# Moving the SSD mask build and the skip term from ScalarE to VectorE, and an earlier first weight cut

### What does this kernel compute?

```python
u = jnp.concatenate([_layernorm(xc) * (1.0 + sc1c) + sh1c,
                     _layernorm(x) * (1.0 + sc1) + sh1], axis=1)
...
z, xbc, dt, rw, gq, gk, gv, gd, og = _split(u @ w_in, IN_WIDTHS)
...
def _ssd_chunked(x, dt, log_a, bm, cm):      # both directions, chunks of 128, 8 heads of 64
    xdt = x * dt
    acs = jnp.cumsum(log_a, axis=2)
    seg = acs_h[..., :, None] - acs_h[..., None, :]
    lmat = jnp.exp(jnp.where(tril, seg, -jnp.inf))
    scores = jnp.einsum('nclhd,ncshd->nhcls', c_h, b_h) * lmat
    y_diag = jnp.einsum('nhcls,ncshp->nclhp', scores, xdt)
    ...                                      # states carried from chunk to chunk, y_off
y = y + ssd_d.astype(f32)[:, None] * xs
```

### Which lines change?

Three things move. The high cut of the first piece of w_in goes ahead of the last row copy on ScalarE, and its low cut on VectorE ahead of the second modulation; with that the first low part of u follows the second full u. The build of lax goes from ScalarE (eight instructions, one for each head) to one VectorE product with broadcast operands, placed behind the chunk's y and ahead of the state update. The skip term D * x goes from ScalarE (eight instructions, in place in xst) to one VectorE product into yo, for chunks 2 and 3.

```diff
--- before.py
+++ after.py
@@ -504,11 +504,11 @@
                                ACT.Copy).then_inc(*a_uT.inc((t, hf)))
             if n >= 2 and n < 5:
                 row_copy(n - 2)
+        in_hi(act, 0)
         row_copy(3)
         act.wait_ge(*a_uT.val((TILES[5], 1)))
         act.wait_ge(*a_mod.val(1))
         u_hi(0)
-        in_hi(act, 0)
         u_hi(1)
         in_hi(act, 1)
         for k in range(2, 8):
@@ -544,6 +544,8 @@
             v.tensor_scalar(xn[:, n % 2, :], src6(t), mvA[:, n, 0:1], sdA[:, 1, n:n + 1], ALU.subtract,
                             ALU.mult).then_inc(*a_xn.inc(t))
         for sec in range(2):
+            if sec:
+                in_lo(v, 0)
             v.wait_ge(*a_rT.val(sec))
             v.scalar_tensor_tensor(out=modc[:, sec, :, :], in0=ps[4 + 2 * sec][:, 0:256].rearrange("p (n r) -> p n r", r=32)[:, :, 0:2],
                                    scalar=float(sec), in1=bc(cc("adab", 8 * sec, 8), 2), op0=ALU.add,
@@ -561,10 +563,7 @@
             v.wait_ge(*made)
             v.tensor_tensor(ul[:, k, :], uT[:, k, :], f(uh(k)), ALU.subtract).then_inc(*a_ul.inc(k))
         made = u_full(0)
-        in_lo(v, 0)
-        u_lo(0, made)
-        made = u_full(1)
-        for k in range(1, 8):
+        for k in range(8):
             now = made
             if k < 7:
                 made = u_full(k + 1)
@@ -905,8 +904,9 @@
         return [k for k in keys(SU[d], every) if k[0][0] < 5 or k[1] not in last.split()]
 
     s_pe = [Signal(sem(f"ssd_mm{d}"), ssd_keys(d, "xT ex bT ~seg0 ~seg1 ~y ~o st", "bT st")) for d in range(2)]
-    s_act = [Signal(sem(f"ssd_scalar{d}"), [k for k in ssd_keys(d, "xst ex btk ~e0 ~e1 ~xd lx", "btk lx") if k != ((0, d), "lx") and (k[1] != "xd" or k[0][0] < 4)]) for d in range(2)]
-    s_dve = [Signal(sem(f"ssd_vector{d}"), ssd_keys(d, "~gt xdt xde ~sc0 ~sc1 ~yo ~ys ~yd H", "xde H")) for d in range(2)]
+    s_act = [Signal(sem(f"ssd_scalar{d}"), ssd_keys(d, "xst ex btk ~e0 ~e1", "btk")) for d in range(2)]
+    s_dve = [Signal(sem(f"ssd_vector{d}"), [k for k in ssd_keys(d, "~gt xdt xde ~sc0 ~sc1 ~yo ~ys ~yd lx H", "xde lx H")
+                                            if k != ((0, d), "lx")]) for d in range(2)]
 
     def ssd_pe(pe, d):
         B, bA, bB = SB[d], ps[2 * d], ps[2 * d + 1]
@@ -943,7 +943,7 @@
             if x:
                 if i < 5:
                     pe.wait_ge(*PA.val((u, "btk")))
-                pe.wait_ge(*PA.val(((i - 1, d), "lx")))
+                pe.wait_ge(*PV.val(((i - 1, d), "lx")))
                 for hf, b in enumerate((bA, bB)):
                     if hf:
                         pe.wait_ge(*PA.val((u, "ex")))
@@ -977,7 +977,7 @@
         B, bA, bB = SB[d], ps[2 * d], ps[2 * d + 1]
         P, PA, PV = s_pe[d], s_act[d], s_dve[d]
         for i in range(6):
-            u, pu, x = (i, d), (i - 1, d), i >= 2
+            u, pu = (i, d), (i - 1, d)
             act.wait_ge(*P.val((u, "xT")))
             if i:
                 act.wait_ge(*PV.val((pu, "yd" if i > 2 else "xdt")))
@@ -993,19 +993,8 @@
                 for hf, b in enumerate((bA, bB)):
                     act.wait_ge(*P.val((u, f"seg{hf}")))
                     act.activation(B["sct"][:, hf * 512:(hf + 1) * 512], b[:, :], ACT.Exp).then_inc(*PA.inc((u, f"e{hf}")))
-                if i < 4:
-                    act.wait_ge(*PV.val((u, "xdt")))
-                    for h in range(8):
-                        o = B["xst"][:, 64 * h:64 * h + 64]
-                        m = act.activation(o, o, ACT.Copy, scale=sdd[:, h:h + 1])
-                    m.then_inc(*PA.inc((u, "xd")))
                 yield
                 yield
-            if 1 <= i < 5:
-                at = 16 * ORD[d][i + 1] + 8 * d
-                for h in range(8):
-                    m = act.activation(B["lax"][:, 128 * h:128 * h + 128], C(f"g128_{d}"), ACT.Copy, scale=las[:, at + h:at + h + 1])
-                m.then_inc(*PA.inc((u, "lx")))
             if i < 5:
                 yield
 
@@ -1041,15 +1030,20 @@
                 if i < 4:
                     v.tensor_tensor(ydst, bA[:, :], yo_, ALU.add).then_inc(*PV.inc((u, "ys")))
                     v.wait_ge(*PV.val((u, "ys")))
-                    v.wait_ge(*PA.val((u, "xd")))
+                    v.tensor_tensor(h8(yo_), h8(xst), bc(sdd[:, :], 64), ALU.mult).then_inc(*V.inc())
+                    v.wait_ge(*V.val())
                 else:
                     v.tensor_tensor(yo_, bA[:, :], yo_, ALU.add).then_inc(*PV.inc((u, "ys")))
                     v.wait_ge(*PV.val((u, "ys")))
                     v.wait_ge(*s_dve[1 - d].val(((7 - i, 1 - d), "yd")))
-                v.tensor_tensor(ydst, ydst, xst if i < 4 else yo_, ALU.add).then_inc(*PV.inc((u, "yd")))
+                v.tensor_tensor(ydst, ydst, yo_, ALU.add).then_inc(*PV.inc((u, "yd")))
                 if i == 4:
                     v.wait_ge(*PV.val((u, "yd")))
                     v.tensor_tensor(ydst, ydst, zx[:, b6 - 2, :], ALU.mult).then_inc(*V.inc())
+            if 1 <= i < 5:
+                la = las[:, 16 * ORD[d][i + 1] + 8 * d:16 * ORD[d][i + 1] + 8 * d + 8]
+                v.tensor_tensor(lax.rearrange("p (h s) -> p h s", h=8), bcm(C(f"g128_{d}"), 8), bc(la, 128),
+                                ALU.mult).then_inc(*PV.inc((u, "lx")))
             if x:
                 yield
             if i < 5:
```

### What does the profiler show before the change?

The page is one execution under the profiler, slowest core; times in us unless marked ns, Lnnn a source line. Parts: engine busy times, 40 slices in busy tenths (PEclk is TensorE's granted clock), DMA queues, the critical chain, the costliest instruction groups (busy, mean ns, idle before and its releaser), DMA issues.

```text
span 2882.0 us, 42287 instructions
## 1 busy us (share of the span) xinstructions
PE 2727.0 (95%) x17110; PEld 2099.5 (73%) x17110; DVE 1718.6 (60%) x3109; ACT 1161.9 (40%) x2102; POOL 215.3 (7%) x212
## 2 busy tenths in 40 slices
PE   6998998889999999999988999999999998999998
PEld 6887767774766776666646766888888775788887
DVE  5256876666677777777646786432334688433333
ACT  3323553221365555565513338322223327432232
POOL 0000000000022122222200120000000030000000
PEclk9998998999999999999999989999999999999999
DMA  6210002424488989999975330324224240223321
GB/s 236 88 59 23 1 3 76 123 62 167 156 319 337 348 346 358 352 361 349 356 293 185 95 89 9 120 70 139 73 81 131 92 110 12 89 87 95 117 67 65
DMA packets 186543, 442.40 MB, mean 154 GB/s; under 512 B 21283, under 2 KB 110694, under 8 KB 167014
## 3 DMA queue, kind: packets, MB, share of 16 engines
q1 hardware_dynamic: 161862, 396.59, 38.3%
q0 software_dynamic: 24480, 43.04, 5.0%
HBM read 426.43 MB, written 38.29 MB: 161 GB/s over the span
## 4 chain that ended last, share of the span: by engine, by line
PE 80%; DVE 9%; DMA 5%; ACT 4%; issue 2%; SPq 0%; POOL 0%; ACTq 0%; DVEq 0%; POOLq 0%
PE ps L296 19%; PE ps L297 19%; PE ps L298 19%; PE ps L2522 6%; DMA ring<-in_ew 3%; PE ps L1519 2%; PE ps L2036 2%; PE ps L2548 2%; PE ps L2761 1%; PE ps L2240 1%; DVE Pb L3508 1%; DMA yr<-y_rows 1%; DVE spA L2458 1%; PE ps L3394 1%; PE ps L1854 1%
## 5 line engine op out<-in xcount | busy, mean ns | idle before, releaser
L2973 DVE TENSOR_TENSOR wf<-ring,wf 128x1024 fp32r<-128x1024 f32 (+1 forms) x152 | 181.6, 1196 | 312.0 <-ACT wf L2969 311.7
L2969 ACT ACTIVATE wf<-ring 128x1024 fp32r<-128x1024 f32 (+1 forms) x152 | 156.8, 1033 | 347.6 <-PE ps L298 347.6
L296 PE MATMUL ps<-hxh,wf 128*128 128x512 f32 (+1 forms) x736 | 279.9, 380 | 2.3 <-DVE hxl L3136 2.3
L297 PE MATMUL ps<-hxl,wf 128*128 128x512 f32 (+1 forms) x736 | 279.5, 380 | 0.0
L298 PE MATMUL ps<-hxh,wf 128*128 128x512 f32 (+1 forms) x736 | 279.5, 380 | 0.0
L2458 DVE TENSOR_TENSOR spA<-ring,spA 128x1024 fp32r<-128x1024 f32 x156 | 184.5, 1221 | 101.0 <-ACT spA L2453 100.8
L2522 PE MATMUL ps<-ring,hdT 128*128 128x512 f32 x520 | 234.8, 594 | 0.8 <-issue 0.8
L2453 ACT ACTIVATE spA<-ring 128x1024 fp32r<-128x1024 f32 x156 | 157.7, 1054 | 51.8 <-DMA ring<-in_ew 43.9
L2458 DVE TENSOR_TENSOR spB<-ring,spB 128x1024 fp32r<-128x1024 f32 x104 | 124.1, 1221 | 67.6 <-ACT spB L2453 64.9
L2522 PEld LDWEIGHTS ps<-ring,hdT 128*128 128x128 f32 x520 | 93.8, 190 | 94.3 <-issue 91.1
L296 PEld LDWEIGHTS ps<-hxh,wf 128*128 128x128 f32 x736 | 138.4, 188 | 28.9 <-DVE hxl L3136 2.8
(11 more groups left out here) (623 smaller groups left out, 6135.7 us busy)
## 6 DMA issues: line engine op xcount, KB each, us to landing
ring<-in_ew SPq DMA_DIRECT2D x65, 2048.0 KB, 12.1
ring<-in_ew SPq DMA_DIRECT2D x65, 1024.0 KB
ring<-in_w_in SPq DMA_DIRECT2D x17, 2048.0 KB, 8.0
ring<-in_w_gate SPq DMA_DIRECT2D x20, 1024.0 KB, 5.6
ring<-in_w_up SPq DMA_DIRECT2D x20, 1024.0 KB, 8.1
ring<-in_w_down SPq DMA_DIRECT2D x16, 1024.0 KB, 5.1
adaw<-in_ada_w SPq DMA_DIRECT2D x24, 512.0 KB, 6.5
ring<-in_w_out SPq DMA_DIRECT2D x6, 2048.0 KB, 8.2
```

The source lines that it names most:

```text
L296: pe.matmul(o, lhs[0], rhs[0], start=start, stop=False)
L297: pe.matmul(o, lhs[0], rhs[1], start=False, stop=False)
L2969: act.activation(item_part(n)[0], item_raw(n), ACT.Copy).then_inc(*w_hi.inc(n))
L2973: v.tensor_tensor(item_part(n)[1], item_raw(n), f(item_part(n)[0]), ALU.subtract).then_inc(*w_lo.inc(n))
```

### How long did it take before?

| | |
|---|---|
| time, median of 3 | 2883.77 us (2883.65 to 2884.49) |
| profiled execution, its own time / its span | 2883.77 us / 2882.0 us |
| busy share of the span | PE 95%, DVE 60%, ACT 40%, POOL 7% |
| chain that ended last | PE 80%, DVE 9%, DMA 5%, ACT 4%, issue 2% |
| SSD/GLA, 310 to 341 us (31.00 us): busy | PE 29.81, DVE 26.35, ACT 19.66 us; granted clock 1.00 |
| SSD/GLA, 369 to 405 us (36.00 us): busy | PE 34.35, DVE 30.83, ACT 16.37 us; granted clock 1.00 |

### What was expected?

Both touched places were taken to set the end: the start, where TensorE's first projection waits, and VectorE's order in SSD/GLA. 3.9 + 10.3 = 14 us of loss gave 2898 us, expected between 2890 and 2903.

### Faster or slower?

| | before | after |
|---|---|---|
| time, median of 5 | 2884.49 us (2883.65 to 2890.08) | 2900.39 us (2896.90 to 2905.96) |
| profiled execution, its own time / its span | 2883.77 / 2882.0 us | 2902.8 / 2901.0 us |

What follows compares the result with a forecast made beforehand.

Steps and rivals of the forecast that it cites:

- The start: Kernel start: the row copy waits for the weights' transfer, so TensorE's first projection moves from 42.81 to about 46.7, +3.9 us.
- That ScalarE's build was worth nothing: SSD/GLA: VectorE's cq and ScalarE's build end together, so removing the 2.44 us builds frees almost nothing.
- The rival: SSD/GLA: ScalarE's builds really pace the stage, so 3 x 2.3 = 6.9 us comes back; chance of faster 0.03.
- Chunks 2 and 3: SSD/GLA, VectorE before the state update: build and scaling in both directions, less 0.5 idle, cost 3.4 us each.
- Chunk 4: SSD/GLA, VectorE between adding y and the state update: lax alone in both directions costs 2.5 us.
- Chunk 1: SSD/GLA, VectorE's added work beside a slow TensorE: costs about 1 us.

### Why was the prediction right, and which step it lacked?

The prediction said 2898 us; 2900.39 were measured, 15.9 above the 2884.49 of before (18.4 by the median of all 25 executions). Main cause: VectorE's six builds of lax for chunks 2 to 4 and its scalings stand ahead of the state update and of the gate work that TensorE and ScalarE wait for. Left out on VectorE, the six builds bring each chunk from 30.73 us (at full clock) back to 28.46, and chunk 4 and the end from 37.7 to 35.44; left out on ScalarE in the kernel before, the same six builds change nothing (55.21 us for chunks 2 and 3 with them and without). These prices come from one profiled execution of each kernel. The whole time without VectorE's six builds, 1.0042 times that before, lies below the changed kernel's 1.0057, but the intervals overlap. Work of 2.4 us that was free became work of 1.14 us that is paid in full. Of the 15.9 us by the marks in the profiled executions, the builds are 6.8, the late start 4.1, TensorE's lower clock in chunks 2 and 4 about 2.7, what is left over for the scalings 1.7, and the stretch ahead of chunk 2 0.65.

Step by step:

- **The start, forecast 3.9.** That the cut ahead of the row copy makes the copy wait for the transfer of w_in is right: ScalarE idles for 5.62 us ahead of the cut, the copy starts at 40.80, the first projection at 46.49 instead of 42.81, 3.7 late. With the start alone changed the ratio is 1.0015 (about 4 us), and the stage behind the projection began 4.4 late, so the projection gave nothing back.
- **That ScalarE's build was worth nothing.** Right: with six of the builds left out the kernel before took 2883.88 us beside 2884.56. Before, VectorE's cq ended at 321.92, ScalarE came free from the build and one copy behind it at 321.97, and the exponential, which waits for cq and for its engine, began at 321.96: two chains ended together, and the chain of waits can name only one of them. The rival, 6.9 us faster, was the reading of that chain by itself.
- **Chunks 2 and 3, forecast 3.4 each.** At full clock each took 30.73 instead of 27.61, 3.1 more: the builds 2.27, and 0.85 left over, which fits the two scalings less the 0.51 of idle time, though no run leaves them out alone. The forecast took 1.95 for a build and a scaling, where its own rows add to 1.92; that changes little. The Trainium skill, "VectorE: DVE Perf Modes", in its section on the TRN2 errata, gives (N + 151) / 0.96 ns for adding two fp32 tensors of N elements, an estimate of 1.22 us for N = 1024. The trace agrees for these products: 1.22 a build, of which 1.14 stand on the chain.
- **Chunk 4, forecast 2.5.** 2.8 in the changed kernel, 2.3 at full clock.
- **Chunk 1, forecast about 1.** 0.65 in the changed kernel's profiled execution, but 1.45 to 3.2 in other executions with the same build on VectorE, with a granted clock of 0.76 in the first and 0.70 to 0.63 in the others over the 36.4 us ahead of chunk 2. That the forecast comes near the 0.65 is partly luck.
- **The step that the prediction lacked: the clock.** It priced the stage at the speed of before and had no term for a slower TensorE in chunks 2 to 4. VectorE's added work makes TensorE stand still (1.5 us at a stretch, 3.21 busy of 5 us from 325 to 330), and the granted clock falls to 0.70 in that stretch and to 0.50, 1.2 GHz, from 330 to 335. Chunk 2 took 32.91 us and not 30.73. With throwaway matmuls in the longest of those gaps the clock stayed at 1.00 and the chunk took 30.73, so the fall came from the standing still and cost 2.2 us. A shorter fall in chunk 3, to 0.66 for 5 us, cost nothing: that chunk took 30.71. The 2.2 is about what the forecast's 14 is short of 16, but the closeness of the sum is partly luck, as small misses of the other terms cancel. The Trainium skill, "TensorE: Matmul & The Clock Gate", Part 1, lists the same two levels and puts the lower one down to an idle engine. The run with the gaps filled agrees that TensorE's idle time matters, though here it stood still for no more than 1.5 us at a stretch.

The place of the new products is part of the loss, not all of it: put behind the products with the scores, the same products on VectorE cost the SSD part 6.9 us instead of 11.8 in the profiled execution, with VectorE busy 4.92 and 4.96 of 5 us; its whole time, 1.0041 times that before, has an interval that overlaps the changed kernel's. Not settled: how far the late start and the SSD part's loss overlap. Alone they measured ratios of 1.0015 and 1.0059, together 1.0057, with intervals of about 0.001 to 0.002 to each side; by the traces the SSD part lost 14.7 us alone and 11.8 with the late start, and 2.6 of that difference stand ahead of chunk 2, where the clock differed.

### What carries over to other kernels?

Where engines hand short pieces to one another, look at who ends second before taking work off the engine that the chain of waits names: here the two ended 0.05 us apart, and 2.4 us taken off the named one brought nothing. Price moved work by the idle time that the receiving engine has at that place in its order, not by which engine does it faster, and add what the engines behind it lose when they stand still. An instruction that waits for a transfer belongs behind everything on that engine that could run without it.

### What was not expected of the hardware?

A standstill of TensorE of 1.8 in 5 us, in pieces of 1.5 us and less, came with a granted clock of 0.70 and was followed by half clock for the next 5 us and 0.78 in the 5 after that; it cost 2.2 us in a chunk of 31, where the same matmuls with the longest gap filled ran at 1.00. In that filled kernel a standstill of nearly the same sum, TensorE busy 3.45 of 5 us from 330 to 335, left the clock at 1.00 there and in the 5 us after. And the lower clock ahead of chunk 2 lasted differently long in kernels whose instructions there are the same: VectorE's first product for y of chunk 2 came between 37.7 us (granted clock 0.76) and 40.3 us (0.63) behind its first copy of the gate's matmul.
